# A two-layer hybrid backbone: other orders in the first round and in the attention stage, three transpose banks, one output bank

## The diff under test

In the setup, TensorE makes products of the identity, into a bank that is free then, after each of the squares 3 to 7. The low parts of the first three weight slabs and the two silu rows, made by GpSimd before, are made by VectorE; the third slab is split two tiles earlier. The tables are loaded into other buffers (H and sgf) once five tiles of h are ready. In the first round gf chunks 1 and 2 come ahead of the gate products of direction 0, g chunks 0 and 1 come between the two directions' gate products, and g chunk 2 comes after the Fourier product; the silu of gf moves ahead of the first gates on ScalarE and about there on VectorE, and y_lo goes from GpSimd to VectorE. In attention TB has three banks for two and O one for two; the copy of O comes one tile earlier on ScalarE and carries the factor 0.5. The first tile's mix goes from VectorE to GpSimd, between two units of block 6.

```diff
@@ -213,14 +212,15 @@
             h_high(k - 2)
+            if k == 4:
+                act.wait_ge(hl, 4)
+                split_hi(2)
             if k in (5, 6):
                 tanh_rows(k - 5)
-        act.wait_ge(hl, 10)
-        split_hi(2)
         h_high(KT - 2)
...
-    def vector(dve):
+    def vector(dve, split_lo, silu_rows):
         nc.vector.memset(eps[:], EPS).then_inc(est, 1)
@@ -298,6 +298,8 @@
+        split_lo(0)
+        split_lo(1)
@@ -315,6 +317,10 @@
             h_low(k - 1)
+            if k == 4:
+                split_lo(2)
+            elif k >= 6:
+                silu_rows(k - 6)
         h_low(KT - 1)
@@ -339,6 +345,10 @@
         pe.wait_ge(one, 1)
+        for k in range(3, KT):
+            pe.wait_ge(sqd, k + 1)
+            for i in range(6):
+                nc.tensor.matmul(W4[:, 0:P], ident[:], ident[:], start=True, stop=True)
         pe.wait_ge(sad, KT - 1)
@@ -415,13 +425,13 @@
-        cb_ld, thb, thp, sbd = sem("cond_rows_loaded"), sem("tanh_rows"), sem("tanh_rows_times_c"), sem("silu_rows")
+        cb_ld, thb, sbd = sem("cond_rows_loaded"), sem("tanh_rows"), sem("silu_rows")
...
-        tab_pieces = [(A[:, 0:half], slice(0, half)), (B[:, 0:half], slice(half, TAB_N))]
+        tab_pieces = [(H[:, 0:half], slice(0, half)), (sgf[:, 0:half], slice(half, TAB_N))]
@@ -476,7 +486,7 @@
-            sp.wait_ge(hl, 4)
+            sp.wait_ge(hl, 10)
@@ -518,7 +528,7 @@
-                            act.wait_ge(tab_l, 2)
+                            act.wait_ge(s_gf, 3)
@@ -554,6 +564,15 @@
+            def silu_gf(t, first):
+                if first:
+                    act.wait_ge(tab_l, 2)
+                else:
+                    act.wait_ge(mf, t)
+                for c, (at, n) in enumerate(CHUNKS):
+                    act.wait_ge(s_gf, 3 * t + c + 1)
+                    nc.scalar.activation(sgf[:, at:at + n], slab[:, c, 0:n], ACT.Tanh, scale=0.5).then_inc(tgf, 1)
+
@@ -593,25 +612,27 @@
                 nc.scalar.activation(u_hi[:], u[:], ACT.Copy).then_inc(uh, 1)
-                if not first:
+                if first:
+                    split_hi(t, SLAB_G)
+                else:
                     act.wait_ge(yd, t)
...
                 nc.scalar.activation(ab_hi[:], W4[:, 0:256], ACT.Copy).then_inc(abh, 1)
+                if first:
+                    silu_gf(t, True)
                 gates(t, 0, first)
-                split_hi(t, SLAB_G)
+                if not first:
+                    split_hi(t, SLAB_G)
                 act.wait_ge(yr, t + 1)
...
                 if not first:
-                    act.wait_ge(mf, t)
-                for c, (at, n) in enumerate(CHUNKS):
-                    act.wait_ge(s_gf, 3 if first else 3 * t + c + 1)
-                    nc.scalar.activation(sgf[:, at:at + n], slab[:, c, 0:n], ACT.Tanh, scale=0.5).then_inc(tgf, 1)
+                    silu_gf(t, False)
                 gates(t, 1, first)
@@ -632,7 +653,19 @@
-            set_vector(dve)
+            def split_lo(j):
+                dve.wait_ge(wh[j % 2], j // 2 + 1)
+                hi, lo = (buf[:, j % 2].rearrange("p k n -> p (k n)") for buf in (w_hi, w_lo))
+                if j == SLAB_GF:
+                    hi, lo = gf_hi[:, 0:D], gf_lo[:, 0:D]
+                nc.vector.tensor_tensor(lo, wraw[:, j % 2, :], v32(hi), ALU.subtract).then_inc(wl[j % 2], 1)
+
+            def silu_rows(w):
+                dve.wait_ge(thb, w + 1)
+                nc.vector.scalar_tensor_tensor(out=silu_b[:, w, :], in0=wm1[:, w, :], scalar=1.0, in1=silu_b[:, w, :],
+                                               op0=ALU.add, op1=ALU.mult).then_inc(sbd, 1)
+
+            set_vector(dve, split_lo, silu_rows)
@@ -644,6 +677,14 @@
+                stt = nc.vector.scalar_tensor_tensor
+
+                def silu_gf(c):
+                    at, n = CHUNKS[c]
+                    dve.wait_ge(tgf, 3 * t + c + 1)
+                    stt(out=sgf[:, at:at + n], in0=sgf[:, at:at + n], scalar=1.0, in1=slab[:, c, 0:n],
+                        op0=ALU.add, op1=ALU.mult).then_inc(sgfd, 1)
+
@@ -671,6 +712,7 @@
+                    silu_gf(0)
@@ -725,9 +766,7 @@
-                        if first:
-                            dve.wait_ge(s_gf, 3)
-                        else:
+                        if not first:
@@ -739,12 +778,17 @@
+                if first:
+                    silu_gf(1)
+                    silu_gf(2)
                 direction(0)
+                if first:
+                    dve.wait_ge(yh, 1)
+                    tt(y_lo, xf[:], v32(y_hi), ALU.subtract).then_inc(yl, 1)
                 scan(0)
-                for c, (at, n) in enumerate(CHUNKS):
-                    dve.wait_ge(tgf, 3 * t + c + 1)
-                    stt(out=sgf[:, at:at + n], in0=sgf[:, at:at + n], scalar=1.0, in1=slab[:, c, 0:n],
-                        op0=ALU.add, op1=ALU.mult).then_inc(sgfd, 1)
+                if not first:
+                    for c in range(3):
+                        silu_gf(c)
                 direction(1)
@@ -805,24 +847,17 @@
                 split_lo(t, SLAB_G)
-                pool.wait_ge(yh, t + 1)
-                sub(y_lo, xf[:], v32(y_hi), ALU.subtract).then_inc(yl, 1)
+                if not first:
+                    pool.wait_ge(yh, t + 1)
+                    sub(y_lo, xf[:], v32(y_hi), ALU.subtract).then_inc(yl, 1)
                 if not last:
...
-            split_lo(0, SLAB_U, True)
-            split_lo(0, SLAB_F, True)
-            for w in range(2):
-                pool.wait_ge(thb, w + 1)
-                sub(wm1[:, w, :], wm1[:, w, :], silu_b[:, w, :], ALU.mult).then_inc(thp, 1)
-                pool.wait_ge(thp, w + 1)
-                sub(silu_b[:, w, :], wm1[:, w, :], silu_b[:, w, :], ALU.add).then_inc(sbd, 1)
             pool.wait_ge(modk, KT)
...
             nc.gpsimd.memset(gw[:], 0.0).then_inc(zero, 1)
-            split_lo(0, SLAB_GF, True)
             loops(pool, body)
@@ -926,14 +961,17 @@
                 if first:
-                    slab_product(t, SLAB_GF, True, (1,))
+                    slab_product(t, SLAB_GF, True, (1, 2))
                 pe.wait_ge(gwl, t + 1)
...
                 gate_products(t, 0)
-                slab_product(t, SLAB_GF, first, (2,) if first else range(3))
+                if first:
+                    slab_product(t, SLAB_G, True, (0, 1))
+                else:
+                    slab_product(t, SLAB_GF, False)
                 gate_products(t, 1)
                 dft_product(t)
-                slab_product(t, SLAB_G, first)
+                slab_product(t, SLAB_G, first, (2,) if first else range(3))
                 pe.wait_ge(pql, t + 1)
@@ -1586,8 +1625,8 @@
-        TB = ctx.enter_context(nc.psum_tensor("TB", [P, 2, 512], F32))
-        O = ctx.enter_context(nc.psum_tensor("O", [P, 2, 512], F32))
+        TB = ctx.enter_context(nc.psum_tensor("TB", [P, TB_BANKS, 512], F32))
+        O = ctx.enter_context(nc.psum_tensor("O", [P, 512], F32))
@@ -1624,9 +1663,9 @@
-        def n_par(b, u, x):
-
-            return (tiles(b) * u + x) % 2
+        def tb_bank(b, u, x):
+
+            return (tiles(b) * u + x) % TB_BANKS
@@ -1710,7 +1749,7 @@
-                nc.scalar.activation(ost[:, s, u, :], O[:, u % 2, :], ACT.Copy).then_inc(oe, 1)
+                nc.scalar.activation(ost[:, s, u, :], O[:], ACT.Copy, scale=0.5).then_inc(oe, 1)
@@ -1740,14 +1779,14 @@
                             act.wait_ge(pv, tiles_before(b) - before + min(x + 1, before))
-                        nc.scalar.activation(pt_hi[:, x, :], TB[:, n_par(b, u, x), :], ACT.Copy).then_inc(ph, 1)
-                        if x in head_steps(b):
-                            take(head, b, 4 * u + head_steps(b).index(x) + AHEAD - 1)
-                        if x == 1:
+                        nc.scalar.activation(pt_hi[:, x, :], TB[:, tb_bank(b, u, x), :], ACT.Copy).then_inc(ph, 1)
+                        if x == 0:
                             if u:
...
                                 copy_o(b - 1, 1 - s, 3)
+                        if x in head_steps(b):
+                            take(head, b, 4 * u + head_steps(b).index(x) + AHEAD - 1)
                         if is_block(b, NB - 1):
@@ -1836,9 +1874,13 @@
+                    if is_block(b, NB - 2) and u == 1:
+                        first_sum()
+                    elif is_block(b, NB - 2) and u == 2:
+                        first_mixed()
...
-            out_pool(pool)
+            out_rest()
@@ -1858,8 +1900,8 @@
-                if x == 0 and not (is_block(b, 0) and u < 2):
-                    pe.wait_ge(oe, 4 * b + u - 1)
+                if x == 0 and not (is_block(b, 0) and u == 0):
+                    pe.wait_ge(oe, 4 * b + u)
@@ -1883,10 +1925,15 @@
                             pe.wait_ge(pn, 4 * b + u + 1)
-                        if not (is_block(b, 0) and u == 0 and x < 2):
-                            pe.wait_ge(pl, n - 1)
+                        if u == 0 and x < 2:
```

(54 more changed lines are left out.)

## What the kernel has to compute

```python
# x (1, 1024, 1024) latent tokens, ctx (1, 256, 1024) context tokens, all float32
for layer in range(2):
    sh, sc, gt = modulation(c, w_mod, b_mod)           # silu(c) @ w_mod + b_mod
    h_lat = rms_norm(x, g_pre) * (1 + sc) + sh         # the same for h_ctx, from c_ctx
    if layer == 0: y = lru_fourier_layer(h_lat, h_ctx, ...)
    else:          y = window_gqa_layer(h_lat, h_ctx, ...)
    x = x + gt * rms_norm(y, g_post)                   # ctx too after layer 0
# layer 0: z = h @ w_in, split into u, g, f, gf (1024 columns each)
#   u -> conv of 4 taps -> in two directions: a, b from sigmoid gates, h[n] = a[n]*h[n-1] + b[n]
#   f -> 2-D Fourier mix (over tokens and 128 channels of a group) -> @ w_f
#   y = concat([r * silu(g), fourier * silu(gf)]) @ w_out
# layer 1: q (16 heads of 64), k, v (4 heads), g; rotary; each block of 128 queries sees the
#   block before, its own, the next (|distance| <= 128), all 256 context keys and a sink logit
#   y = (softmax(q k / 8) v * silu(g)) @ w_out
```

## Where the time went without the edit

| what | value |
|---|---|
| time, median of 3 runs | 1547.27 us (1544.95 to 1547.94) |
| the profiled execution: its time, its span | 1549.56 us, 1547.8 us |
| busy share: TensorE, VectorE, ScalarE, GpSimd | 90%, 55%, 47%, 38% |
| TensorE's wait before the row sums (L344) | 21.5 us |
| ScalarE's wait for the row sums, 20 to 26 us | 4.7 us |
| product that spreads the root (L349), six together | 3.98 us |
| one attention unit of 5 tiles, by pt_lo 1302.86 to 1310.31 us | 7.45 us |
| busy in 1280 to 1320 us: TensorE, VectorE, ScalarE, GpSimd | 38.25, 35.24, 34.59, 24.85 us |
| normalisation by GpSimd (L1827), one unit | 4.46 us |
| copy of the output bank (L1713) | 0.59 us |

### Its profile

How to read it: one execution, slowest core, us unless ns; L and a number is a source line. 1 busy time by engine, 2 the same in 40 slices (tenths; PEclk the granted TensorE clock), 3 DMA queues, 4 the chain that set the end, 5 groups by cost and what they waited for, 6 DMA issues and landing times. The chain is left out here.

```text
span 1547.8 us, 20035 instructions
## 1 busy us (share of the span) xinstructions
PE 1390.6 (90%) x7152; PEld 1160.6 (75%) x7152; DVE 854.9 (55%) x1217; ACT 730.4 (47%) x1147; POOL 586.6 (38%) x274
## 2 busy tenths in 40 slices
PE   3879999999999999848999976999996999998897
PEld 2658788888888888737888855778885888887676
DVE  6885768686767768642111124122221788888532
ACT  5364646383737464542212213222221888887511
POOL 1322323323232223244434414334442566665642
PEclk9889999999999999979999987999998899999999
DMA  9312121312222212074343425624335533240684
GB/s 385 119 68 94 55 94 54 106 45 103 71 81 68 88 60 75 0 254 162 109 136 95 119 96 181 166 92 132 97 110 140 175 118 103 75 143 29 183 232 128
DMA packets 95284, 179.61 MB, mean 116 GB/s; under 512 B 10464, under 2 KB 57344, under 8 KB 92928
## 3 DMA queue, kind: packets, MB, share of 16 engines
q1 hardware_dynamic: 95232, 178.93, 35.9%
HBM read 123.84 MB, written 45.11 MB: 109 GB/s over the span
## 5 line engine op out<-in xcount | busy, mean ns | idle before, releaser
L832 PE MATMUL slab<-h_hi,w_hi 128*128 128x512 f32 x720 | 258.5, 359 | 7.3 <-DVE h_lo L279 7.3
L834 PE MATMUL slab<-h_hi,w_lo 128*128 128x512 f32 x720 | 257.7, 358 | 0.0
L833 PE MATMUL slab<-h_lo,w_hi 128*128 128x512 f32 x720 | 257.5, 358 | 0.0
L797 POOL TENSOR_TENSOR w_lo<-wraw,w_hi 128x1024 fp32r<-128x1024 f32 x31 | 78.7, 2539 | 341.2 <-ACT w_hi L507 341.2
L1827 POOL TENSOR_TENSOR probs<-probs,rdenom 128x2560 f32<-128x2560 f32 (+1 forms) x32 | 136.6, 4269 | 59.8 <-DVE rdenom L1784 59.8
L832 PEld LDWEIGHTS slab<-h_hi,w_hi 128*128 128x128 f32 x720 | 135.8, 189 | 29.8 <-DVE h_lo L279 7.5
L1506 PE MATMUL slab<-h_hi,w_hi 128*128 128x512 f32 (+1 forms) x352 | 136.7, 388 | 17.8 <-DVE h_lo L1428 17.0
L833 PEld LDWEIGHTS slab<-h_lo,w_hi 128*128 128x128 f32 x720 | 135.8, 189 | 22.2
L834 PEld LDWEIGHTS slab<-h_hi,w_lo 128*128 128x128 f32 x720 | 135.7, 188 | 22.2
L1236 PE MATMUL Y<-wo_hi,m_hi 128*128 128x512 f32 x320 | 128.2, 401 | 23.2 <-DVE wo_lo L1151 20.9
L1507 PE MATMUL slab<-h_lo,w_hi 128*128 128x512 f32 (+1 forms) x352 | 136.0, 386 | 0.0
(11 more groups left out here) (275 smaller groups left out, 3038.3 us busy)
## 6 DMA issues: line engine op xcount, KB each, us to landing
wraw<-in_w_in SPq DMA_DIRECT2D x32, 512.0 KB, 3.4
wm<-in_wm SPq DMA_DIRECT2D x32, 512.0 KB, 3.5
mixT<-work SPq DMA_DIRECT2D x16, 640.0 KB, 3.7
mraw<-mixT SPq DMA_DIRECT2D x20, 512.0 KB, 5.2
wm<-in_wm SPq DMA_DIRECT2D x8, 1024.0 KB, 15.2
q_parts<-qT SPq DMA_DIRECT2D x32, 256.0 KB, 4.8
oT<-o_out SPq DMA_DIRECT2D x8, 1024.0 KB, 3.9
work<-in_xT SPq DMA_DIRECT2D x8, 640.0 KB, 8.1
```

The source lines that it names most:

```text
L832: nc.tensor.matmul(out, l_hi, r_hi, start=start, stop=False)
L833: nc.tensor.matmul(out, l_hi, r_lo, start=False, stop=False)
L834: return nc.tensor.matmul(out, l_lo, r_hi, start=False, stop=stop)
```

## Forecast, written ahead of the run

The prediction took TensorE, busy for 90% of the span, to bound the kernel. Its terms 3 + 7 + 8 + 6 = 24 us, less 2 for new waits, gave 1525 us, with 1514 to 1536 us eight times in ten.

## On the chip

Run time went down by 1.2%.

The changed kernel takes 1526.97 us (median of 4 runs, 1524.08 to 1529.89); the kernel before takes 1546.11 us (median of 4, 1542.05 to 1547.94). The ratio is 0.988, with a 95% interval of 0.985 to 0.9909, so 19 us are gone. The profiled execution took 1524.08 us, with a span of 1522.3 us against 1547.8 us.

A forecast was written before the change was run, and what follows sets the result against it.

The forecast's parts named there:

- Contention in the setup: Between 60 and 65 us, splits and silu rows leave GpSimd, so both engines stop slowing each other: about 7 us.
- Full pace for the row sums: In the setup, filling products bring TensorE to full pace for row sums and the root's spread: about 3 us.
- Round one's wait of 11.1 us: TensorE's wait for ScalarE's gate tanh; two thirds of a slab product move into it: about 8 us net.
- give-back: Round one: silu of gf precedes the first gates, so the next round waits for the scan; included in 8 us net.
- The first tile's mix on GpSimd: From 1415 to 1425 us TensorE idles 5.4 us while VectorE mixes; moving the mix to GpSimd gains 6 us.
- GpSimd has room: Near the end, GpSimd can take the first tile's mix between its normalisations; the ground for the 6 us.
- Attention: Bank changes in attention counted as zero: third transpose bank removes nothing, single output bank's copy ready about when needed.
- third transpose bank: In attention, removes nothing, because the value product issued before each transpose already waited for the same split.
- one output bank: In attention, copy ready about when needed, zero; opposite case: 32 units wait, some 25 us, near 1551 us.

## Afterwards

### Why the prediction was right in the total and wrong in its parts

The forecast was 1525 us (1514 to 1536); 1526.97 us was measured. The total is partly luck: all four terms of the sum were too large, and an attention gain that the forecast counted as zero made up for most of it.

- **Main cause, the start of the kernel.** Some 9 of the 19 us are gained there: VectorE and GpSimd no longer slow each other in the setup, and TensorE makes the g products in round one where it stood idle for 11.1 us. From the row sums (the sums of squares, TensorE's first products that the result needs) to the end of round two's backward scan the trace has 185.5 us before and 174.5 us after; a second trace with the old setup and round one has 183.3 us, two more of the new ones 175.7 and 176.6 us. With the edits of the setup alone (without the moved table loads and the earlier split of the third slab) the kernel took 1538.48 us against 1545.64 (ratio 0.9957, interval 0.994 to 0.9973), and that stretch 179.1 us. So some 4 to 6 us belong to the setup and 2.5 to 4.6 us to the new order of round one with the moved loads and split, which no run takes apart.
- **Contention in the setup, forecast at 7 us: mechanism right, size too large.** The forecast took TensorE's wait for VectorE's low part of h, 5.3 us, and 2 us of clock as gained in full. With only the two silu rows put back on GpSimd, VectorE's pair of operations went from 1.68 to 5.84 us (5.85 us before) and TensorE waited 6.3 us. The first products then took 46.2 us in place of 39.3, yet round one behind them was 3.5 us shorter, so only 3.4 us remained by round two, and the whole time (1528.45 us, four runs) is not told from 1526.97 us. The step that failed was to add a gain of the setup in full to that of the next stage. Why round one gives it back stays open. What moving the low parts of the slabs alone brings was not tried. The Trainium skill's page "SBUF — State Buffer", section "Who interferes with whom", says that a VectorE instruction with two SBUF inputs contends with a GpSimd instruction that reads SBUF, that the lock is exclusive, and that the order of issue decides who blocks. The trace agrees: with the first tile's mix put back on VectorE, an operation that takes 1.19 us when it comes first took 4.50 us behind GpSimd's and ended 1.08 us after it; and GpSimd's, issued 0.16 us after VectorE's first, took 4.49 us where it takes 3.60 us elsewhere.
- **Full pace for the row sums, forecast at 3 us: it reached the first slab product, not the end.** Without the filling products of the identity the row sums took 4.39 us for 2.29, and the way to the first slab product 16.0 us for 12.6 (12.6 to 14.0 in four traces with them). Round two's scan ended 1.1 us later, no more than the spread between runs, and the kernel took 1527.33 us in one run. The filling is not shown to gain anything in the total: the forecast again took a gain of the setup as one of the whole.
- **Round one's wait of 11.1 us, forecast at 8 us net: 4.7 us measured** against the setup alone (3.8 to 4.7 us with two further traces of the new order). The forecast moved two thirds of a slab product into the wait; it is two of its three chunks, 1024 of 1280 tokens, and took 12.3 us. TensorE's wait for the gates shrank to 1.4 us and the Fourier product behind it ran at full pace (3.8 us for 6.2). But the chain through VectorE and ScalarE, which ends in the scan, was not shortened: from the last of the first products (u and f) to the end of round one's backward scan it is 51.3 us before and 51.5 us after (51.4 and 53.6 us in two more traces of the old order, 51.0 to 53.0 us in three of the new). So TensorE ran out of work behind it, waited 2.1 and 3.5 us, and started round two at granted clock 0.57. The work moved into the wait gained time only until TensorE next needed that chain, at the end of round one. The forecast named this give-back, and took it too small.
- **The first tile's mix on GpSimd, forecast at 6 us: 3.9 us measured** against the same kernel with the mix on VectorE, 33.9 us for 37.8 from block 6, unit 3 on. Between the kernels before and after it is 2.6 us, since the early copy in attention costs 1.2 us in this stretch (37.7 us for 36.5 with that edit alone). "GpSimd has room" was the step that failed: its sum of 2.37 us delayed a sink term of 0.20 us that the next unit's softmax needs, and ScalarE's and TensorE's queues stood behind that, so one unit took 10.8 us in place of 7.2.
- **Attention, forecast at zero: 5.4 us measured** up to block 6, unit 3 (198.8 us to 193.4). It was right that the third transpose bank removes nothing: with two banks in the changed kernel a unit in blocks 3 to 5 took 7.24 us on average, with three 7.25 us, and 7.45 us before. It was right that one output bank makes next to no wait (0.3 us, once). The step that failed was to judge the copy of the output bank only by whether it is ready in time. Put ahead of the exponentials, it no longer stands between the exponentials and the high part of the probabilities (pt_hi) that VectorE waits for. That edit alone in the kernel before brought 5.7 us in attention (193.1 us for 198.8; a second trace with the late copy has 197.6 us, so 4.5 to 5.7 us), and TensorE's wait for pt_lo in blocks 2 to 5 fell from 4.7 to 0.5 us.

The terms by the traces, 9 for the start, 5.4 for attention and 2.6 for the mix, are 17 us and leave about 2 us of the 19 between the medians open, within the spread of single runs (about 6 us between the four runs of either kernel). The profiled spans differ by 25.5 us; 6 us of that lie in a stage with the same code in both, which took 551.5 us in the profiled run of before and 544.5 to 548.2 us in seven other runs.

### What to carry to other kernels

When VectorE operations of one shape differ in length, see what GpSimd does beside them before looking for another cause. A gain in one stage counts in the next only as far as that stage waits for it: follow it through the next stage before adding it up. Ahead of filling a wait of the busiest engine with later work, follow the chain that ends the wait to its own end: if its length stays, part of the wait can come back at the next place that needs it, as here with a granted clock of 0.57 behind it. In an engine's queue the place of a short operation can matter more than a further buffer, and a queue with free time is no free place when a 0.2 us operation that others wait for stands behind the new one.

### What the runs showed of the hardware that was not expected

TensorE fell to half pace in the setup with no wait over 1.6 us: it was busy for 2.80 us of 30 to 35 us, with short modulation products, and was granted 0.50 of full speed from 35 to 40 us. Keeping it busy earlier, from 13 to 21 us, did not prevent that; without the filling products it was 0.63 and 0.68 in 35 to 45 us. The kernel before had 0.77 and 0.89 there.

VectorE can delay GpSimd as well as the other way round: GpSimd's normalisation of 128x2048 elements takes 3.60 us in seven of its eight instances in the kernel before and in all eight in the changed one. It takes 4.49 us in the one that runs beside the mix on VectorE, before and with the mix put back there.
